# DeltaNet heads of a hybrid decoder block: keys projected first, diagonal 32x32 blocks of all heads inverted together on VectorE

**Trace summary.** One profiled execution on the slowest core, in us unless ns is written; L12 is line 12 of the kernel. 1 busy time (PEld: TensorE's weight loads), 2 busy tenths in 40 slices (PEclk: granted clock), 3 DMA queues, 4 the chain that ended last, 5 costly groups with the idle time before them and its releaser, 6 DMA issues.

```text
span 1620.3 us, 20527 instructions
## 1 busy us (share of the span) xinstructions
PE 1527.0 (94%) x7664; PEld 837.8 (52%) x7664; DVE 510.9 (32%) x1128; ACT 237.3 (15%) x483; POOL 104.4 (6%) x83
## 2 busy tenths in 40 slices
PE   7999999999989999799999999999999999999997
PEld 6888888888878886433333333333333333233332
DVE  3465665656551001312131312212113122131132
ACT  1332222222220000001010101101001011010011
POOL 0003232212320000000000000000000000000000
PEclk9999999999999999699999999999999999999999
DMA  4531212121513465299999999999999999999993
GB/s 173 181 126 53 78 52 78 52 78 52 233 39 118 157 247 198 108 401 428 430 428 428 428 428 430 429 428 428 429 430 428 428 428 430 429 428 428 428 430 154
DMA packets 39123, 468.87 MB, mean 289 GB/s; under 512 B 4448, under 2 KB 4832, under 8 KB 8256
## 3 DMA queue, kind: packets, MB, share of 16 engines
q1 hardware_dynamic: 38096, 466.78, 69.3%
q10 hardware_dynamic: 1008, 1.84, 0.3%
HBM read 467.55 MB, written 1.05 MB: 289 GB/s over the span
## 4 chain that ended last, share of the span: by engine, by line
PE 58%; DMA 35%; DVE 4%; issue 1%; ACT 0%; DVEq 0%; SPq 0%; POOLq 0%; POOL 0%
DMA ring<-moe_gu 35%; PE PS L515 15%; PE PS L924 14%; PE PS L946 4%; PE PS L619 3%; PE PS L728 2%; PE PS L712 2%; PE PS L729 2%; PE PS L609 2%; PE PS L828 2%; PE PS L861 1%; PE PS L898 1%; PE PS L567 1%; PE PS L538 1%; PE PS L867 1%
## 5 line engine op out<-in xcount | busy, mean ns | idle before, releaser
L924 PE MATMUL PS<-ring,cqk 128*64 128x512 f32 x1536 | 346.0, 598 | 41.1 <-DMA ring<-moe_gu 25.4
L515 PE MATMUL PS<-xnT,ring 128*128 128x256 f32 x1280 | 309.2, 383 | 0.0
L515 PEld LDWEIGHTS PS<-xnT,ring 128*128 128x128 f32 x1280 | 234.3, 192 | 30.9 <-issue 3.8
L924 PEld LDWEIGHTS PS<-ring,cqk 128*64 128x64 f32 x1536 | 105.1, 137 | 278.2 <-issue 220.5
L1674 DVE TENSOR_SCALAR og<-PS 128x512 f32<-128x512 f32 x32 | 22.1, 692 | 699.4 <-PE PS L924 699.4
L946 PE MATMUL PS<-ring,cv 128*64 128x512 f32 x1024 | 226.8, 595 | 0.0
L946 PEld LDWEIGHTS PS<-ring,cv 128*64 128x64 f32 x1024 | 70.7, 137 | 135.0 <-issue 127.9
L924 PE MATMUL PS<-heads,cqk 128*64 128x512 f32 x512 | 116.9, 598 | 11.2 <-ACT og L1154 11.2
L1707 POOL TENSOR_TENSOR ss<-ss,half_pow 128x4 f32<-128x4 f32 (+1 forms) x23 | 22.1, 960 | 1419.6 <-DVE ss L1174 1110.6
L1144 ACT ACTIVATE thv<-og 128x512 f32<-128x512 f32 x32 | 20.2, 630 | 550.0 <-DVE og L1674 550.0
L1450 DVE TENSOR_TENSOR heads<-heads,PS 128x512 f32<-128x512 f32 (+1 forms) x96 | 59.3, 618 | 110.9 <-PE PS L729 103.7
(11 more groups left out here) (243 smaller groups left out, 1264.1 us busy)
## 6 DMA issues: line engine op xcount, KB each, us to landing
ring<-moe_gu SPq DMA_DIRECT2D x96, 2048.0 KB, 24.0
ring<-moe_down SPq DMA_DIRECT2D x64, 2048.0 KB, 21.7
heads<-moe_gu SPq DMA_DIRECT2D x32, 2048.0 KB, 22.5
ring<-w_gdn SPq DMA_DIRECT2D x24, 1024.0 KB, 4.8
ring<-w_rg SPq DMA_DIRECT2D x8, 1024.0 KB, 4.8
ring<-w_gates SPq DMA_DIRECT2D x8, 1024.0 KB, 4.8
ring<-w_bg SPq DMA_DIRECT2D x8, 1024.0 KB, 4.7
ring<-w_out SPq DMA_DIRECT2D x4, 1024.0 KB, 10.1
```

Of the source, the lines that this page charges most:

```text
L515: ins = mm(PS[:, bank_, t * T:(t + 1) * T], ring4[:, slot, t, k, :], xnT[:, k, :], start=(k == 0), stop=(k == KT - 1))
L924: ins = mm(PS[half * CAP:(half + 1) * CAP, bank_, :], lhsT, rhs, start=(k == 0), stop=(k == KT - 1))
```

**Old kernel.**

| what | before |
|---|---|
| time, median of 3 runs | 1622.09 us (1622.02 to 1622.49) |
| the profiled execution: its time / its span | 1622.1 us / 1620.3 us |
| busy in the span: TensorE / VectorE / ScalarE / GpSimd | 94% / 32% / 15% / 6% |
| DMA: packets, of them under 512 B | 39123, 4448 |
| one head, 213.8 to 262.1 us | 48.3 us: TensorE 47.20, VectorE 28.74, ScalarE 12.23 |
| 20.75 to 93.6 us (RG-LRU rounds) | TensorE busy throughout, DMA share 0.42 |
| 498 to 645 us (merge, output) | TensorE busy 146.13 of 147.0 us |

**Task.**

```python
z = xn @ w_in[l]
qkv = jax.nn.silu(causal_depthwise_conv(jnp.concatenate([q_raw, k_raw, v_raw], axis=-1), gdn_conv_w[l]))
q = jnp.repeat(l2norm(q.reshape(b_sz, t_len, GDN_QK_HEADS, GDN_DK)), rep, axis=2)
k = jnp.repeat(l2norm(k.reshape(b_sz, t_len, GDN_QK_HEADS, GDN_DK)), rep, axis=2)
...
kk = jnp.einsum('bhncd,bhnsd->bhncs', kc, kc)
a_mat = jnp.where(strict, bc[..., None] * kk * decay, 0.0)
t_mat = lax.linalg.triangular_solve(eye + a_mat, jnp.broadcast_to(eye, a_mat.shape),
                                    left_side=True, lower=True, unit_diagonal=True)
u = jnp.einsum('bhncs,bhnsd->bhncd', t_mat, vc * bc[..., None])
w = jnp.einsum('bhncs,bhnsd->bhncd', t_mat, kc * (bc * jnp.exp(gc))[..., None])
...
v_new = u_n - jnp.einsum('bhcd,bhde->bhce', w_n, s)
o = jnp.einsum('bhcd,bhde->bhce', qd_n, s) + jnp.einsum('bhcs,bhse->bhce', a_n, v_new)
s = s * jnp.exp(gl_n)[..., None, None] + jnp.einsum('bhcd,bhce->bhde', kd_n, v_new)
...
o = rms_norm(o, gdn_norm_w[l]) * jax.nn.silu(z_gate.reshape(b_sz, t_len, GDN_V_HEADS, GDN_DV))
yb = o.reshape(b_sz, t_len, GDN_VAL_DIM) @ w_branch_gdn[l]
```

**Change tried.** Keys of all eight heads are projected ahead of the RG-LRU rounds (four pairs of tiles); their products with themselves stay in four PSUM banks. The decay matrices of all heads come from one broadcast load of the cumulated gates and ScalarE exponentials. VectorE forms all 32 systems; their 128 diagonal blocks of 32x32 go through DRAM into one layout, a block to a partition, and are inverted together by 31 steps of back substitution (two operations each), interleaved with the RG-LRU rounds. The inverses go back through DRAM and come in again for each head by eight loads of 128-byte rows. A head then has two joining levels (32 and 64) left, and projects five tiles for the next head. Norms of keys and queries are never applied to them but folded into per-token columns; the state product is replaced by cross products of the two chunks; outputs are kept by token and transposed once at the end. The loops over heads and rounds are written out, one copy of the code a turn. The slots of the ring are dealt out anew: the output weights are loaded after the last head, and the first expert pieces wait for other slots than before.

```diff
+        decay = ringf[:, 6 * SLOT:9 * SLOT].rearrange("p (h w c) -> p h w c", h=VH, w=3)
+        MT = ringf[:, 9 * SLOT:11 * SLOT].rearrange("p (g n j c) -> p g n j c", g=QKH, n=NT, j=2)
+        XU = ringf[:, 11 * SLOT:12 * SLOT].rearrange("p (r u w c) -> p r u w c", r=2, u=4, w=2)
+        UX = ringf[:, 11 * SLOT:12 * SLOT].rearrange("p (w s x) -> p w s x", w=2, s=LB)
...
+                blocks = inv_d.rearrange("(g u i) w s x -> g i s u w x", g=QKH, u=4)
+                for i in range(4):
+                    b = slice(i * LB, (i + 1) * LB)
+                    for w_ in range(2):
+                        sp.dma_start(XU[b, g % 2, :, w_, b], blocks[g, i, :, :, w_]).then_inc(xu_loaded[g % 2], 16)
...
+            sp.dma_start(g_d, gcT[:, :]).then_inc(g_stored, 16)
+            sp.wait_ge(g_stored, 16)
+            g_all = g_d.rearrange("h (n c) -> h n c", n=NT).unsqueeze(0)
+            sp.dma_start(decay[:, :, 0:2, :], g_all.broadcast_to([P, VH, NT, P])).then_inc(g_loaded, 16)
+            sp.dma_start(decay[:, :, 2, :], g_all[:, :, 1, :].broadcast_to([P, VH, P])).then_inc(gx_loaded, 16)
...
+            sp.wait_ge(m_ready, 4 * QKH)
+            for i in range(4):
+                b = slice(i * LB, (i + 1) * LB)
+                sp.dma_start(diag_d[:, i].rearrange("u s c -> s u c"),
+                             MT[b, :, :, :, b].rearrange("p g n j c -> p (g n j) c")).then_inc(diag_stored, 16)
+            sp.wait_ge(diag_stored, 64)
+            sp.dma_start(sysN.rearrange("p s c -> p (s c)"), diag_d.rearrange("u i s c -> (u i) (s c)"))\
+                .then_inc(sys_loaded, 16)
+            fill_rg(2)
+            fill_rg(3)
+            fill_vz(0)
+            sp.wait_ge(*S_act.past("turned"))
+            sp.wait_ge(*S_dve.past("row1"))
+            sp.dma_start(inv_d.rearrange("p w s x -> p (w s x)"), UX.rearrange("p w s x -> p (w s x)"))\
+                .then_inc(inv_stored, 16)
+            load_inverses(0)
+            load_inverses(1)
+            fill_vz(1)
...
+            def key_products(p):
+                pe.wait_ge(*K_dve.past("silu", p))
+                for g in (2 * p, 2 * p + 1):
+                    for n in range(NT):
+                        mm(PS[:, 4 + p, (g % 2) * T + n * P:(g % 2) * T + (n + 1) * P], KQ[:, g, 2 * n, :],
+                           KQ[:, g, 2 * n, :], start=True, stop=True)
+                pe.wait_ge(*K_act.past("sq", p))
+                for g in (2 * p, 2 * p + 1):
+                    for n in range(NT):
+                        o = 400 + n * QKH + g
+                        ins = mm(PS[:, 3, o:o + 1], ksq[:, g % 2, n, :], ones[:, 0:1], start=True, stop=True)
+                ins.then_inc(k_products, 1)
...
+            keys(0, 0, 16)
...
+            keys(2, 0, 16)
+            key_products(1)
+            keys(3, 0, 16)
+            rg_x(0)
+            key_products(2)
+            rg_y(0)
+            key_products(3)
             rg_gates(0)
...
+                mm(PS[:, QKB, 0:3 * P], KQ[:, g, 0, :], KQ[:, g, 1:4, :], start=True, stop=True)
+                mm(PS[:, QKB, 3 * P:4 * P], KQ[:, g, 2, :], KQ[:, g, 3, :], start=True, stop=True)\
+                    .then_inc(*G_pe.ends("qk", g))
...
+                pe.wait_ge(xu_loaded[par], 128 * (g // 2 + 1))
+                pe.wait_ge(*G_pool.past("MM5", g))
+                m_x(5)
+                ahead_v(0, 4)
+                x_m_x(0, 5)
+                pe.wait_ge(*G_act.past("Vp1", g))
+                x_m_x(1, 5)
+                ahead_v(4, 6)
+                pe.wait_ge(*G_dve.past("XB_5", g))
+                m_x(6)
+                ahead_v(6, 8)
+                x_m_x(0, 6)
+                x_m_x(1, 6)
+                ahead_v(8, 10)
+
+                pe.wait_ge(*G_dve.past("UA_6", g))
+                for j in range(2):
+                    ins = mm(PS[:, WB, j * P:(j + 1) * P], XU[:, par, j, 1, :], Vp[:, 0, j, :], start=True, stop=True)
+                ins.then_inc(*G_pe.ends("w0", g))
+                ahead_v(10, 13)
+                pe.wait_ge(*G_dve.past("w0", g))
+                for j in range(2):
+                    ins = mm(PS[:, P1B, j * P:(j + 1) * P], cross[:, j, 0, :], wv[:, 0, j, :], start=True, stop=True)
+                ins.then_inc(*G_pe.ends("rr", g))
+                ahead_v(13, 16)
+                pe.wait_ge(*G_dve.past("rr", g))
+                for j in range(2):
+                    ins = mm(PS[:, WB, T + j * P:T + (j + 1) * P], XU[:, par, 2 + j, 1, :], rr[:, j, :],
+                             start=True, stop=True)
+                ins.then_inc(*G_pe.ends("w1", g))
+                for j in range(2):
+                    ins = mm(PS[:, PXA, j * P:(j + 1) * P], att[:, j, 0, :], wv[:, 0, j, :], start=True, stop=True)
+                ins.then_inc(*G_pe.ends("o0", g))
+                ahead_z(0, 2)
+                pe.wait_ge(*G_dve.past("w1", g))
+                for j in range(2):
+                    o = T + j * P
+                    mm(PS[:, PXA, o:o + P], cross[:, j, 1, :], wv[:, 0, j, :], start=True, stop=False)
+                    ins = mm(PS[:, PXA, o:o + P], att[:, j, 1, :], wv[:, 1, j, :], start=False, stop=True)
+                ins.then_inc(*G_pe.ends("o1", g))
+                ahead_z(2, 14)
...
+                        o = (2 * j + n) * P
+                        ins = tr(PS[:, WB, o:o + P], ogt[:, n, j, :], ident)
+                ins.then_inc(*G_pe.ends("trO", g))
                 if not final:
...
+            def systems():
+                dve.wait_ge(*R_dve.past("bq"))
+                for n in range(NT):
+                    for g in range(QKH):
+                        for j in range(2):
+                            vh = 2 * g + j
+                            o = (g % 2) * T + n * P
+                            dve.wait_ge(decayed, n * VH + vh + 1)
+                            v.scalar_tensor_tensor(MT[:, g, n, j, :], decay[:, vh, n, :], bq[:, n, vh:vh + 1],
+                                                   PS[:, 4 + g // 2, o:o + P], ALU.mult, ALU.mult).then_inc(m_ready, 1)
...
+            def solve(first, stop):
+                S, U = S_dve, UX[:, 1]
+                for c in range(first, stop, -1):
+                    wide = LB - c
+                    outer = tmp[:, 0:c * wide].rearrange("p (s x) -> p s x", s=c)
+                    dve.wait_ge(*S.past("one" if c == LB - 1 else f"row{c + 1}"))
+                    if c == LB - 1:
+                        dve.wait_ge(sys_loaded, 16)
+                    v.tensor_tensor(outer, last(sysN[:, 0:c, c], wide), mid(U[:, c, c:LB], c), ALU.mult)\
+                        .then_inc(*S.ends(f"outer{c}"))
+                    dve.wait_ge(*S.past(f"outer{c}"))
+                    v.tensor_tensor(U[:, 0:c, c:LB], U[:, 0:c, c:LB], outer, ALU.subtract).then_inc(*S.ends(f"row{c}"))
...
+            solve(31, 26)
+            rg_gated(1)
+            solve(26, 22)
+            rg_conv(2)
+            solve(22, 19)
+            rg_cubic(2)
...
-                top = LEVELS - 1
-                for lv in range(1, top):
-                    pe.wait_ge(*G_pool.past(f"MM{lv}", g))
-                    if lv == 1:
-                        pe.wait_ge(*G_act.past("XA", g))
-                        m_x(0, lv)
-                        pj_qk(14, 2 * KT)
-                    else:
-                        pe.wait_ge(*G_dve.past(f"XUA_{lv - 1}", g))
-                        m_x(0, lv)
-                        x_m_x(1, lv - 1)
-                    x_m_x(0, lv)
-                    pj_vz(4 * (lv - 1), 4 * lv - 2)
-                    if lv == 1:
-                        pe.wait_ge(*G_act.past("XB", g))
-                    else:
-                        pe.wait_ge(*G_dve.past(f"XUB_{lv - 1}", g))
-                    m_x(1, lv)
-                    pj_vz(4 * lv - 2, 4 * lv)
```

More of the change, by code:

```diff
@@ L83, in constants @@
     put("neg", np.where(c < s, -BIG, 0.0))
[L84 to L91, removed]
+    put("mask", (s // (2 * LB) == c // (2 * LB)) & (s % (2 * LB) < LB) & (c % (2 * LB) >= LB))
     put("slots", np.tile(np.arange(CAP), 2)[None, :])
@@ L309, in build @@
         F_dve = Steps(sem("f_dve"), ["ms0", "ms1", "o0", "o1"])
[L313 to L318, removed]
+        S_K, S_Q, S_V, S_Z = (2, 3, 4, 11), 4, (0, 2), (1, 3)
+        S_RGX, S_RGY, S_RGG = (0, 2), (1, 3), 5
+        S_MIX = ((0, 4, 1), (2, 5, 3))
+        S_OUT = (8, 9, 10, 11)
+        X_BANK, Y_BANK = (1, 0, 0, 0), (0, 1, 1, 1)
+        K_BANK = (0, 1, 2, 0)
+        PJQ, PJV, PJZ, QKB, P1B, PXA, PXB, WB = range(8)
+        M_BANKS = ((0, 1, 6), (2, 3, 7))
         def piece_slot(k, p):
@@ new lines, in _, with fill_mix @@
+            load_inverses(0)
+            load_inverses(1)
+            fill_vz(1)
+            for g in range(2, QKH):
+                fill_q(g)
+                fill_vz(g)
+                load_inverses(g)
+            def fill_mix(jj, p):
+                j = 2 * jj + p
```

(182 more changed lines are left out.)

1050 lines of the change are left out of this document (468 added, 582 removed).

**Estimate beforehand.** Up to the experts, TensorE was taken as the bound. Savings of 138 us in heads and 4 us in the first, less 8 us waits, 7 us key products and 15 us idle, net about 112 us: 1,510 us, range 1,482 to 1,550.

**After the run.** The edit saved 7.0% of the run time.

The kernel after takes 1507.72 us (median of 4 runs, 1506.57 to 1508.25), against 1622.09 us before (four runs too, 1622.02 to 1622.49): the ratio is 0.9297, 95% interval 0.9285 to 0.9309, so it is 114.4 us faster. The profiled execution took 1506.57 us and has a span of 1504.7 us.

The account below looks back on a forecast made before the run.

Parts of the forecast that it names:

- TensorE sets the pace of a head: Loop over heads: TensorE busy 47.20 of 48.30 us; about 13,200 matmul columns fall to 4,700, a head to 27.4 us.
- products of keys with themselves: Ahead of the heads: key products counted as 7 us of cost against the saving.
- I add 1 us for waits: Each new head: 1 us of waits, as chains are shorter but so is the work filling them; 8 us in all.
- I allow 15 us of idle: Ahead of the first head's values: 15 us of TensorE idle for the serial chain and the recurrence operations.
- the new serial chain: Before the first head: keys, decay, 32 products (11 us), DRAM trip, 62 dependent VectorE operations (22 us), trip back.
- The solve hides beside TensorE's projections: Before the first head: TensorE has about 90 us of projections beside the serial chain with its 62 VectorE operations (22 us).
- The experts only begin earlier: Experts, bound by DMA: should only begin earlier, first pieces landing during the 45 us around routing.
- The way to slower: Heads: 1,024 short block transfers keep them at 48 us, moved keys and exposed solve add 50: about 1,670 us; slower 0.04.
- the sum: Whole kernel: 138 us saved in heads plus 4 in the first, against 8 waits, 7 key products, 15 idle; net about 112.

**Why the prediction was right, and where it was not.**

**The main cause.** The kernel is 114.4 us faster because each DeltaNet head asks TensorE for fewer matmul columns, and TensorE sets the pace of the heads before and after. Heads two to seven take 27.18 us each instead of 47.72. When the old kernel left out only its four middle joining levels (48 products of 128 columns a head) it took 82.1 us less, and its heads 37.45 us. When the new kernel was given 48 such products back in seven heads it took 79.8 us more. The rest of a head's gain, 37.45 to 27.18 us, is the projection tile moved ahead (3.5 us) and the broadcasts of norms and gates, the state product and the transposes; that share is worked out from the two periods and was not run by itself.

**TensorE sets the pace of a head, and about 10 us of products remain in it beside five projected tiles: right.** The prediction took the old head at 48.3 us; the landmarks of the trace give 47.72. It put the new one at 27.4 us without waits; it takes 27.18, 9.9 of them beside the tiles. The products of keys with themselves were put at 7 us and took 6.8.

**"I add 1 us for waits" a head: wrong.** TensorE does not wait at all in the new head: it is busy 27.20 of 27.20 us. The fear was that less projection work between shorter steps would leave gaps. But VectorE's load fell with it, from 28 to 12.1 us a head. That is 8 us of cost that did not come.

**"I allow 15 us of idle" for the new serial chain: too small, by a wait behind the heads and by the clock.** Two waits came from that chain: 2.5 us for a convolution, with VectorE at the 32 products of the systems before it, and 9.8 us for the first head's values, behind the recurrence that the prediction names. Missed was a wait of 8.3 us behind the heads: the output weights, which before had been loaded during them, were now issued after the last head and ahead of the merge weights. With the output weights loaded behind the next merge weights the wait vanished, and the median fell by 5.9 us. Missed too was the clock. Behind the three waits the same products took 5.38 us instead of 3.62, 9.65 instead of 7.07, and some 2.2 us more in the first head. Idle and clock together cost 27 us against the 15 allowed.

**The solve hides beside TensorE's projections: right, but for some 3 us.** With 60 of the 62 VectorE operations of the back substitution left out the kernel took 2.3 us less, by medians whose intervals overlap, and TensorE's wait for the first values shrank from 9.8 to 6.5 us. The rest of the solve runs beside projections of the RG-LRU rounds that TensorE has to do in any case. Its sizes were near: 11 us for the 32 products of the systems, which took 8.4, and 22 us for the 62 operations, which took 21. The two trips through DRAM were never left out. In the kernel after TensorE waits for neither, but the sixteen loads of the first inverses take the queue 7.44 us, and once the first values were worked out ahead of the recurrence, TensorE waited 5.1 us for weights issued behind them. The way to slower, block transfers that take as long as an old head, did not occur: the eight loads of a head were issued within 3.65 us and landed 1.8 us after issue, during a head of 27 us.

**The experts only begin earlier: right.** They start 115.7 us sooner and take 937.7 us, before 937.6.

**Not in the sum:** the first projection began 3.5 us earlier. Of these 1.2 us are the change's: the dropped masks leave 464 KB of constants to load, and TensorE no longer waits for them first, but for the normed input (8.2 us, before 9.4 us for the constants). The other 2.2 us are not. The small projection that follows took 4.80 us, before 7.04, but in runs that edit only later parts it took 4.19 and 4.38 us in the old kernel, and 4.67, 4.99, 7.04 and 7.04 us in the new one.

**Not in the sum either:** the old kernel's last head and the first merge tiles, 457.6 to 520.8 us, had TensorE busy for 58.01 of 63.20 us; 5 us of standing still went with them.

The mechanism was right, and that the total came within 2.3 us was luck: 12 us too little for idle and clock met about 6 us too much for the heads (17.1 us saved in each, besides the moved tile, where 17.3 less 1 stood in the sum) and the 3.5 and 5 us not counted.

**What to carry to other kernels.**

Where one engine is busy throughout a loop at full clock, count the work that a change takes from that engine and price it by a row: here 0.22 us for each 128-column product held to within a microsecond a head, in both kernels. Then look at the ends of the loop rather than inside it, at loads that lost their slack when buffers were dealt out anew, since one queue issues them in order. And when a wait is removed, ask what stands right behind it: putting the first values ahead of the recurrence exchanged a 9.8 us wait for waits of 5.1 and 1.9 us. The products between them took 2.8 us longer, at a mean granted clock of 0.83 where it had been 0.87, and nothing was gained.

**What the runs showed of the hardware.**

**A short wait can cost twice.** The old kernel without its middle levels took 1580.79 us with two waits of 2.0 and 1.1 us in each head, and 1539.26 us with the same arithmetic in another order and without these waits. From the second head to the last a head took 43.97 us on average, against 37.45. Of the 6.5 us between, the waits are 3.1. The rest goes with the granted clock: 0.92, 0.88 and 0.92 in three successive stretches of 43.86 us, and 1.00 without the waits. In one head, where the wait of 2.0 us ends at 192.05 us, it reads:

```profile
191.80:193.80 2.00, 1.70 (x10) 1.12 (x10) 1.41 (x5) 1.48 (x3) 0.00 (x0) 1.00 0.00 0
195.80:197.80 2.00, 2.00 (x6) 1.59 (x5) 2.00 (x8) 0.00 (x0) 0.76 (x1) 0.50 0.00 0
201.80:203.80 2.00, 2.00 (x11) 1.31 (x9) 2.00 (x6) 0.63 (x1) 0.00 (x0) 1.00 0.00 0
```

In the kernel after, the clock was 0.50, the lower of the two levels (1.2 GHz), right behind the waits of 9.8 and 8.3 us. The Trainium skill's page "TensorE: Matmul & The Clock Gate" says under "What's actually happening" that a gate in front of the array passes half or all of the pulses of a 2.4 GHz clock, by how busy the engine has been; these rows agree. Its section "HAM oscillation — how this bites in real kernels" describes a loop that waits for data in every turn and starts the next turn at the lower clock. The run with the two waits is such a loop: the clock fell to 0.50 in each of the heads two to seven, though no wait in them was longer than 2.02 us.

**Transfers of 128-byte pieces were cheap here.** The 128 diagonal blocks are stored as 4096 such pieces, 512 KB in four DMAs: the first was issued at 78.09 us, and the load that waits for all four at 82.50 us, 4.4 us later, with 119 GB/s moved in that stretch. The loads of inverses, 16 KB each, go at the pace of their issue: each lands 1.8 us after its issue, and the eight of a head take 3.65 us to issue, which is 36 GB/s. The Trainium skill's page "DMA: Bandwidth & Descriptors" has in "Measured (HBM→SBUF, 128 partitions, SWDGE, issued from GpSimd)" the rule that transfers under 64 KB are dominated by their descriptors; it is measured on another way of issuing. The loads here point the same way: 16 KB landed in 1.8 us, 1 MB of merge weights in 4.9 us.
